# Who makes the fourth weighted one-hot list of a group of four tokens

**Trace summary.** How to read it: one execution, slowest core, us unless ns; L and a number is a source line. 1 busy time by engine, 2 the same in 40 slices (tenths; PEclk the granted TensorE clock), 3 DMA queues, 4 the chain that set the end, 5 groups by cost and what they waited for, 6 DMA issues and landing times.

```text
span 1617.5 us, 30357 instructions
## 1 busy us (share of the span) xinstructions
PE 1592.9 (98%) x11922; PEld 1507.2 (93%) x11922; DVE 1263.5 (78%) x1950; ACT 972.3 (60%) x1244; POOL 243.2 (15%) x333
## 2 busy tenths in 40 slices
PE   8999999999999999999999999999999999999999
PEld 8999999999999999988888888999999888899997
DVE  6976467999999778777777777887899565779974
ACT  7786565545555777655555555786655357565542
POOL 0000000002766777511011110000000000100000
PEclk9999999999999999999999999999999999999999
DMA  8445353777555666788887886633555554345553
GB/s 314 157 134 181 118 191 124 234 228 236 177 185 187 202 209 209 265 259 254 256 254 252 254 252 231 232 133 134 195 195 203 195 176 152 131 160 207 208 185 128
DMA packets 73805, 323.41 MB, mean 200 GB/s; under 512 B 8663, under 2 KB 9047, under 8 KB 55744
## 3 DMA queue, kind: packets, MB, share of 16 engines
q1 hardware_dynamic: 58736, 285.18, 52.5%
q0 software_dynamic: 5568, 19.38, 3.8%
q10 hardware_dynamic: 9360, 16.92, 2.9%
HBM read 303.62 MB, written 17.83 MB: 199 GB/s over the span
## 4 chain that ended last, share of the span: by engine, by line
PE 77%; DVE 15%; ACT 4%; DMA 2%; issue 1%; ACTq 0%; SPq 0%; DVEq 0%
PE bank L653 13%; PE bank L654 13%; PE bank L655 13%; PE bank L1064 6%; PE bank L1065 6%; PE bank L1066 6%; PE bank L995 4%; DVE lo_u L2448 4%; PE bank L999 4%; PE bank L998 4%; DVE wlo L2060 2%; DMA aside<-a_out 2%; DVE oh L2461 2%; PE bank L1007 1%; DVE nl L2042 1%
## 5 line engine op out<-in xcount | busy, mean ns | idle before, releaser
L1708 ACT ACTIVATE hi_u<-raw_u 128x1024 fp32r<-128x1024 f32 x256 | 271.6, 1061 | 231.9 <-PE bank L1064 142.6
L2060 DVE TENSOR_TENSOR wlo<-raw,whi 128x2048 fp32r<-128x2048 f32 (+1 forms) x142 | 314.9, 2217 | 83.2 <-PE bank L653 69.2
L1468 ACT ACTIVATE whi<-raw 128x2048 fp32r<-128x2048 f32 x137 | 263.5, 1924 | 65.6 <-PE bank L653 58.7
L995 PE MATMUL bank<-xh,hi_u 128*128 128x256 f32 x1024 | 287.2, 280 | 5.3 <-DVE lo_u L2448 4.4
L998 PE MATMUL bank<-xl,hi_u 128*128 128x256 f32 x1024 | 281.6, 275 | 0.0
L999 PE MATMUL bank<-xh,lo_u 128*128 128x256 f32 x1024 | 281.6, 275 | 0.0
L2448 DVE TENSOR_TENSOR lo_u<-raw_u,hi_u 128x1024 fp32r<-128x1024 f32 x192 | 237.9, 1239 | 37.5 <-PE bank L995 26.1
L653 PE MATMUL bank<-nh,whi 128*128 128x256 f32 x904 | 250.5, 277 | 4.8 <-DVE nl L2042 3.8
L654 PE MATMUL bank<-nl,whi 128*128 128x256 f32 x904 | 248.6, 275 | 0.0
L655 PE MATMUL bank<-nh,wlo 128*128 128x256 f32 x904 | 248.6, 275 | 0.0
L995 PEld LDWEIGHTS bank<-xh,hi_u 128*128 128x128 f32 x1024 | 196.3, 192 | 10.8 <-issue 5.2
(11 more groups left out here) (452 smaller groups left out, 3460.8 us busy)
## 6 DMA issues: line engine op xcount, KB each, us to landing
raw<-in_weights SPq DMA_DIRECT2D x138, 1024.0 KB, 4.8
raw_u<-in_experts SPq DMA_DIRECT2D x256, 512.0 KB, 4.2
aside<-a_out ACTq DMA_DIRECT2D x64, 256.0 KB, 3.5
a_in<-aside POOLq DMA_DIRECT2D x64, 256.0 KB, 3.8
const<-in_const SPq DMA_DIRECT2D x1, 1409.0 KB, 9.4
const<-in_const POOLq DMA_DIRECT2D x1, 1409.0 KB, 9.2
h<-in_x SPq DMA_DIRECT2D x2, 512.0 KB, 5.0
raw<-in_weights SPq DMA_DIRECT2D x2, 512.0 KB, 7.4
```

The lines of the kernel that those rows point to most:

```text
L995: mm = pe.matmul(out, w[0][:, kp], x_hi, start=(k == 0), stop=False)
L1468: a(A(whi[:, n % HIGH, :], raw[:, n % RAW, :], ACT.Copy), S("weights_hi"))
L1708: a(A(hi_u[:, u % HIGH_U, :], raw_u[:, u % RAW_U, :], ACT.Copy), S("unit_high"))
L2060: v(V.tensor_tensor(wlo[:, n % LOW, place], raw[:, n % RAW, place], whi[:, n % HIGH, place].bitcast(F32), ALU.subtract), S("weights_split" ...
```

**Starting point.**

| stretch | TensorE busy | VectorE busy | ScalarE busy | GpSimd busy |
|---|---|---|---|---|
| whole span, us | 1592.9 (98%) | 1263.5 (78%) | 972.3 (60%) | 243.2 (15%) |
| 393 to 430 us | 36.05 | 35.74 | 18.37 | 23.44 |
| 430 to 470 us | 39.76 | 38.74 | 23.49 | 28.32 |
| 470 to 510 us | 39.07 | 38.64 | 20.65 | 26.77 |
| 510 to 540 us | 29.97 | 26.20 | 18.08 | 22.19 |

**Task.**

```python
def block(xb):
    ...
    top_s, pos = lax.top_k(cand_s, P_TOPK)
    eidx = jnp.take_along_axis(cand_i, pos, axis=-1)
    g = jax.nn.softmax(top_s, axis=-1)
    u = expert_down[eidx]
    a = jax.nn.gelu(jnp.einsum('thkd,td->thk', u, xb), approximate=False)
    coef = (g * a.astype(jnp.float32)).astype(xb.dtype)
    return jnp.einsum('thk,thkd->td', coef, expert_up[eidx])
```

**Modification.** ScalarE makes the fourth list of each of the first 32 groups, with two activations over a row of 0 to 127: the absolute distance |s - i| from the token's first key, then the positive part of gate - gate x distance, which is the gate where the distance is 0, and 0 elsewhere. The negated gates (`gate_less`) are made once, by a copy with a scale of -1. TensorE waits for both makers of lists; VectorE waits for ScalarE's last list before it writes into the place that `gate_less` shares with the next block's `gate_inv`. ScalarE makes a pair's second list, and the next pair's first, behind the copy of the pair's first group and ahead of the Gelu.

```diff
@@ -362,6 +362,7 @@
         sel_at = aside.at
         last_hots = Area(aside.at)("last_hots", 2, 2, P, dt=F32R)
         sel_0 = aside("sel_0", 3, P)
+        gate_less = Area(aside.at)("gate_less", P)
         gate_inv = aside("gate_inv", P)
         sel_1 = aside("sel_1", 3, P)
         gate_high = aside("gate_high", P, dt=F32R)
@@ -1001,6 +1002,8 @@
 
             def spread_group(g):
                 pe.wait_ge(S("oh1_made"), g + 1 - sum(x < g for x in HALVED))
+                if g < SPLIT_FROM:
+                    pe.wait_ge(S("oh1_last"), g + 1)
                 pe.wait_ge(S("oh2_made"), GROUP * (g + 1))
                 bank = open_("G", turns_of(g)[0])
                 for j in range(GROUP):
@@ -1739,6 +1742,14 @@
                     act.wait_ge(S("hots_high"), n + 1)
                     A(hots(n)[:, 1, :], hots(n)[:, 0, :].bitcast(F32), ACT.Copy, scale=ratio_of(GROUP * g + j - P)).then_inc(S("hots_low"), 1)
 
+            def last_list(g):
+
+                if g >= 2:
+                    full("G", turns_of(g - 2)[0])
+                x, at = first_of(g)[:, GROUP - 1, :], GROUP * g + GROUP - 1
+                a(A(x, cst("iota"), ACT.Abs, scale=-1.0, bias=sel_T(0, at)))
+                a(A(x, x, ACT.Relu, scale=gate_less[:, at:at + 1], bias=sel_T(2, at)), S("oh1_last"))
+
             def halves_high(g):
 
                 for i, turn_ in enumerate(turns_of(g)):
@@ -1772,14 +1783,18 @@
                     bank = full("sel", tb)
                     drain(A((sel_0, sel_1)[tb][:, :, :], bank[:, 0:3 * P].rearrange("p (c t) -> p c t", c=3), ACT.Copy),
                           "sel", tb)
+                    if tb == 0:
+                        a(A(gate_less[:, :], sel_0[:, 2, :], ACT.Copy, scale=-1.0))
                 for g in groups_of(q)[:1]:
                     if g in ORDER_OF:
                         halves_high(g)
                     else:
                         spread_out(g)
-                for g in groups_of(q + 1)[:1]:
+                for g in groups_of(q)[1:] + groups_of(q + 1)[:1]:
                     if g in ORDER_OF:
                         low_hots(g)
+                    elif g < SPLIT_FROM:
+                        last_list(g)
                 bank = full("A", q)
                 if q >= 1:
                     act.wait_ge(S(f"aside{(q - 1) % 2}"), 16 * ((q + 1) // 2))
@@ -2456,7 +2471,7 @@
                     full("G", turns_of(max(x for x in range(g) if x not in ORDER_OF))[0])
                 elif g >= 2:
                     full("G", turns_of(g - 2)[0])
-                for j in range(GROUP):
+                for j in range(GROUP if g >= SPLIT_FROM else GROUP - 1):
                     at = GROUP * g + j
                     last = V.tensor_scalar(first_of(g)[:, j, :], cst("iota"), sel_T(0, at), sel_T(2, at),
                                            ALU.is_equal, ALU.mult)
@@ -2465,6 +2480,7 @@
             def gate_halves():
 
                 drained("sel", 1)
+                dve.wait_ge(S("oh1_last"), SPLIT_FROM)
                 g = sel_1[:, 2, :]
                 v(V.tensor_copy(gate_high[:, :], g))
                 v(V.tensor_scalar(gate_inv[:, :], gate_high[:, :].bitcast(F32), 1.2e-38, None, ALU.max))
```

**Forecast.** TensorE, nearly without a gap, was taken to set the time, with VectorE costing the stage 4 to 5 us. New waits of 7 to 8 us less those gave plus 2 to 3 us: 1620.2 us, range 1615.5 to 1624.

**Outcome.** The edit hardly moved the run time (+0.27%).

The kernel takes 1622.11 us (median of 15 runs, 1619.93 to 1624.03) against 1617.71 us of before in the same comparison: a ratio of 1.0027, with a 95% interval of 1.002 to 1.0034. It is slower by 4.4 us. The profiled execution of after has a span of 1620.3 us.

What follows compares the result with a forecast made beforehand.

Steps and rivals of the forecast that it cites:

- The net rise: Whole kernel: new waits, partly in place of old ones that vanish, add 2 to 3 us, 0.15%.
- VectorE's lateness: Stage from about 393 to 533 us: VectorE costs it 4 to 5 us, nearly all of which can come back.
- the second list comes late: Twelve pairs with a second group: ScalarE's list, behind the first group's copy, comes 0.4 us late, about 5 us in all.
- The usual lateness: Second group of a pair: ScalarE's list there at 430.55, 0.4 us late for TensorE.
- the pair with an exponential and two groups: One of twelve pairs: ScalarE also loads the exponential's table, 1.3 us, making its list some 1.6 us later still.
- the price of the new waits: TensorE's waits for late second lists, plus the later gates at the stage's end: 7 to 8 us in sum.
- VectorE's later start on the second block's gates: Stage's end: VectorE's gates work waits for the 32nd list, about 1.4 us, of which 1 us counted.
- The rival that the prediction named: ScalarE's two activations take nearer 0.5 us, most lists arrive in time, VectorE's waits vanish: 1614 us; faster by over 0.2%: 0.13.
- partly in place of: Same stage: the 7 to 8 us of new waits partly replace the 4 to 5 us of old ones, which vanish.

**Why the prediction was right in direction and short in size.**

The change made the kernel 4.4 us slower, 1622.1 us, because ScalarE makes the fourth list of a pair's second group of four tokens too late in its order, and TensorE, which sets the time of this stage, stands still for it. With nothing but that list moved up, between ScalarE's two roundings of units, where it was waiting, the kernel took 1613.4 us: the place costs 8.7 us, and hides a gain of about 5.

- The forecast was 1620.2 us with a range of 1615.5 to 1624, which holds the time; it reaches from 2.4 us below the time of before to 6.1 us above, so it would have held a gain as well. But it gave the best chance, 0.50, to a change within 0.2% and 0.37 to a slower one; the kernel is slower by 0.27%. The net rise was put at 2 to 3 us and was 4.4; the prediction's own terms, 7 to 8 us less 4 to 5, leave 2 to 4.
- That VectorE's lateness costs the stage 4 to 5 us, nearly all of which comes back, was right and a little low: with the fourth lists of 30 of the 32 groups made by no engine the kernel took 5.1 us less (1613.19 against 1618.32), and with the second list moved up ScalarE makes them all and the kernel still took 4.9 us less. The waits recorded at the matmuls, 2.4 us, were less than half of that. The larger estimate was the better one: in the same stretch the weight loads show 13 stops for low halves, 5.1 us, where the matmuls show seven.
- That the second list comes late in each of the twelve pairs with two groups was right: TensorE's spreading matmuls, which multiply the lists, have twelve waits that they did not have, and each of these waits ends 0.10 us behind ScalarE's list. The usual lateness, put at 0.4 us, is 0.30 us as the matmuls show it and 0.46 us as the weight loads do. The list itself was put at 0.8 us, with 391 ns for each activation. They take 403 and 493 ns: the second has two columns as operands, its scale and its bias. The Trainium skill, ScalarE: Activation LUTs, section "What ACT_TABLE_LOAD costs", gives 186 ns and 0.833 ns an element for an activation without such columns, and about 93 ns more for each of them; by that, an estimate, they take 386 and 479 ns. The trace agrees within 5%, and the step from one to two columns is 90 ns.
- That the pair with an exponential and two groups is later still, by a table load, was right: its wait is 1.89 us, against some 2.0 by the prediction's terms.
- The step that failed is the price of the new waits, put at 7 to 8 us with every pair but one at 0.4 us. The waits recorded at the matmuls add to 7.9 us, and by the two runs that differ in the place of the second list alone they are worth 8.7 us; but they lie elsewhere than the sum had them. Nine of the twelve take 0.3 us each. The pair behind the second exponential was taken for a usual one and takes 1.75 us: the list for its first group, put in front of the Gelu, delayed that by 1.0 us, and with it the two roundings behind which this pair's copy and second list stand. The last group of the block was taken for a usual one too and takes 0.84 us: ScalarE's copy of the second block's keys and gates, 0.49 us, also stands ahead of its list. VectorE's later start on the second block's gates, counted at 1 us, shows as 0.6 us. With VectorE making three lists again (the exponential's pair, the pair behind the other exponential, the last group) the kernel took 1616.5 us, so these three carry 5.6 us.
- The rival that the prediction named, two activations of 0.5 us together and 1614 us, did not occur: they take 0.9 us. But its other half, that VectorE's waits vanish once the lists are in time, is in the main what the run with the list moved up shows, at 1613.4 us, with 1.1 of the 2.4 us at the matmuls left.
- That the new waits come "partly in place of" the old ones was right in kind. When VectorE goes on making all four lists, the fourth for nobody, the kernel takes 1623.4 us, 1.3 us more than with the change: the relief seems worth 1 to 2 us there instead of 5. The likely reason is that VectorE catches up while TensorE waits for ScalarE: with VectorE's work as before, TensorE's waits for low halves are 1.6 us instead of 2.4. The times alone do not separate this run from the change; the stage of its trace is 1.5 us longer.

**What to carry to other kernels.**

When work is moved to an engine with room, its busy share says only that it fits; what it costs is read from where it stands in that engine's order: the chain from its last release to the engine that waits. Here the same 29 us of ScalarE work cost 4.4 us with 12 of the 32 lists in one place and brought 4.9 us with them in another, a gap ahead of a wait that was there anyway. Look also at the places that are not like the others, with a table load or a change of phase: three of twelve carried most of the loss.

**What the runs showed of the hardware.**

An activation of 128x128 with one column operand took 403 ns and one with two took 493 ns, more than the 360 ns that VectorE takes for a whole list in one instruction. The absolute value and the positive part brought no table load: with and without the change there are 5 at the Gelu's line and 4 at the exponential's, 1,283 ns each. The Trainium skill, ScalarE: Activation LUTs, section "Table sets: the hidden batching unit", has it that such cheap functions are in every set; the trace agrees.

In the profile TensorE's waits are understated at its matmuls: the same stop showed as 0.46 us at the weight load and 0.30 us at the matmul. Before the change the matmuls show 2.4 us of waits for low halves and the weight loads 5.1 us; leaving out 30 of VectorE's lists gave back 5.1 us, though 1.3 us of these waits at the matmuls, 2.1 us at the weight loads, stayed.
